# Memory attention of the sample sequences: keys of the next sequence turned and scored ahead of the output of this one

## The edit

TensorE, VectorE and ScalarE each get a `begin(b)`, the part of a sequence up to its exponentials, and a `sequence(b)`, the rest. On TensorE and ScalarE `begin` of the next sequence goes ahead of the rest of this one; on VectorE it goes between the normalising of `pr` and the copy to `pT`. The turning of the keys now waits for the `pT` copy of two sequences before in place of one before, and is followed by the wait for the exponentials of the sequence before. The loads of the first two sequences are issued ahead of the load loop, the first without the wait for the outputs of the tile before; the later loads keep their wait for `o_ready` of two sequences before, and the buffers keep their number.

```diff
--- before.py
+++ after.py
@@ -1654,6 +1654,15 @@
             step(at(eng, NT + 1), False, False, True, True)
             step(at(eng, NT + 2), False, False, False, True)
 
+        def sequences(eng, step):
+
+            with eng.Fori(0, DEC_B // 2 - 1) as it:
+                pair = Pair(eng, it)
+                for k in range(2):
+                    step(Turn(pair, k), False)
+            step(at(eng, DEC_B - 2), False)
+            step(at(eng, DEC_B - 1), True)
+
         def is_sample(t):
             return isinstance(t.pair.it, int) and t.t == NT - 1
 
@@ -1692,15 +1701,21 @@
             sp.dma_start(cat[0:SAMPLE, 0, AW:D], OB[NT - 1][0:SAMPLE]).then_inc(in_loaded[0], 16)
             sp.dma_start(x_sb[0:SAMPLE, 0, :], x_sample.rearrange("b t d -> (b t) d")).then_inc(in_loaded[0], 16)
 
+            def cached(b):
+                for src, dst in ((cache_k, kv), (cache_v, vs)):
+                    sp.dma_start(dst[:, b.p, :, :], src[0][b.t].rearrange("(c p) h d -> p c (h d)", p=P)
+                                 ).then_inc(b_loaded[b.p], 16)
+
+            sp.wait_ge(mk_turned, 1)
+            cached(at(sp, 0))
             sp.wait_ge(ev["o_ready"], at(sp, NT - 2).now)
-            with sp.Fori(0, DEC_B // 2) as it:
+            cached(at(sp, 1))
+            with sp.Fori(1, DEC_B // 2) as it:
                 pair = Pair(sp, it)
                 for k in range(2):
                     b = Turn(pair, k)
                     sp.wait_ge(sq_ev["o_ready"], b.back2)
-                    for src, dst in ((cache_k, kv), (cache_v, vs)):
-                        sp.dma_start(dst[:, b.p, :, :], src[0][b.t].rearrange("(c p) h d -> p c (h d)", p=P)
-                                     ).then_inc(b_loaded[b.p], 16)
+                    cached(b)
             sp.wait_ge(spare_stored, 64)
 
         @block.gpsimd
@@ -1784,7 +1799,7 @@
                 if c:
                     if is_sample(t):
 
-                        def sequence(b):
+                        def begin(b):
                             act.wait_ge(sq_ev["k_turned"], b.now)
                             act.wait_ge(sq_ev["scored"], b.back1)
                             act.activation(kT[:, 0:2, :], t_ps[0][:, :].rearrange("p (h k) -> p h k", h=2), ACT.Copy)
@@ -1793,7 +1808,12 @@
                             act.wait_ge(sq_ev["p_turned"], b.back1)
                             exps(SAMPLE, sq_ev["max_ready"], b.now).then_inc(sq_ev["exps_done"], 1)
 
-                        all_steps(act, DEC_B, sequence)
+                        def sequence(b, last):
+                            if not last:
+                                begin(b.next)
+
+                        begin(at(act, 0))
+                        sequences(act, sequence)
                     else:
                         act.wait_ge(ev["p_turned"], t.back1)
                         exps(P, ev["max_ready"], t.now).then_inc(ev["exps_done"], 1)
@@ -1896,9 +1916,11 @@
                                             across(gain[:, 4 * j:4 * j + 4], P), ALU.mult)
                 return ins
 
-            def sequence(b):
+            def begin(b):
+                maxima(SAMPLE, sq_ev["scored"], b.now, sq_ev["p_ready"], b.back1).then_inc(sq_ev["max_ready"], 1)
+
+            def sequence(b, last):
                 n = SAMPLE
-                maxima(n, sq_ev["scored"], b.now, sq_ev["p_ready"], b.back1).then_inc(sq_ev["max_ready"], 1)
                 dve.wait_ge(sq_ev["exps_done"], b.now)
                 dve.reciprocal(sst[0:n, 3, :], sst[0:n, 2, :])
                 dve.drain()
@@ -1972,7 +1996,8 @@
                 if c:
                     t = s.prev.prev
                     if is_sample(t):
-                        all_steps(dve, DEC_B, sequence)
+                        begin(at(dve, 0))
+                        sequences(dve, sequence)
                     else:
                         dve.wait_ge(ev["exps_done"], t.now)
                         dve.reciprocal(sst[:, 3, :], sst[:, 2, :])
@@ -2049,13 +2074,17 @@
                                         start=(k == 0), stop=(k == n - 1))
                 return ins
 
-            def sequence(b):
+            def begin(b):
                 pe.wait_ge(b_loaded[b.p], b.dma2)
-                pe.wait_ge(sq_ev["pT_ready"], b.back1)
+                pe.wait_ge(sq_ev["pT_ready"], b.back2)
                 turn_k(b.p).then_inc(sq_ev["k_turned"], 1)
+                pe.wait_ge(sq_ev["exps_done"], b.back1)
                 pe.wait_ge(sq_ev["kT_ready"], b.now)
-                pe.wait_ge(sq_ev["exps_done"], b.back1)
                 scores(SAMPLE).then_inc(sq_ev["scored"], 1)
+
+            def sequence(b, last):
+                if not last:
+                    begin(b.next)
                 pe.wait_ge(consts, 1)
                 pe.wait_ge(sq_ev["p_ready"], b.now)
                 turn_p(SAMPLE).then_inc(sq_ev["p_turned"], 1)
@@ -2128,7 +2157,8 @@
                         pe.wait_ge(ev["lg_taken"], t.back1)
 
                         pe.matmul(m_ps[:, :], zeros[:, 0:P], zeros[:, :], start=True, stop=True, skip_group_check=True)
-                        all_steps(pe, DEC_B, sequence)
+                        begin(at(pe, 0))
+                        sequences(pe, sequence)
                         pe.wait_ge(sq_ev["o_ready"], at(pe, DEC_B - 1).now)
                         pe.sem_inc(ev["o_ready"], 1)
                     pe.wait_ge(ev["oT_ready"], t.now)
```

## The program it belongs to

```python
def memory_and_moe(h, mk, mv, p):
    hn = rmsnorm(h, p['norm2'])
    q = rmsnorm((hn @ p['mem_w_q']).reshape(*lead, MEM_HEADS, MEM_HEAD_DIM), p['mem_q_g'])
    s = jnp.einsum('blhd,bmhd->bhlm', q, mk, ...) * (MEM_HEAD_DIM ** -0.5)
    pr = jax.nn.softmax(s, axis=-1)
    o = jnp.einsum('bhlm,bmhd->blhd', pr, mv.astype(jnp.float32)).astype(h.dtype)
    h = h + o.reshape(*lead, MEM_WIDTH) @ p['mem_w_o']
    return h + moe(rmsnorm(h, p['norm3']), p)
...
xs = memory_and_moe(h, cache_mem_k[l], cache_mem_v[l], p)   # xs: the eight sample sequences, 8 x 8 tokens
```

## Where the time went without the edit

| | |
|---|---|
| time, median of three runs | 10913.88 us |
| profiled execution: its own time / its span | 10862.07 us / 10860.4 us |
| TensorE matmul busy, whole span | 9702.2 us (89%) |
| VectorE busy / ScalarE busy, whole span | 7327.7 us (67%) / 4545.8 us (42%) |
| the eight sequences, about 4745 to 4890 us | TensorE busy 83.66 us, VectorE 30.16 us, ScalarE 24.92 us of 145 us |
| granted TensorE clock there, as a share of 2.4 GHz | 0.56 |
| granted clock in the tiles before (3360 to 4650 us) | 0.98 |
| DMA in the eight sequences, mean | 44 GB/s, 12% of the DMA engines |

### Profiler output for the unedited kernel

How to read it: one execution, slowest core, us unless ns; L and a number is a source line. 1 busy time by engine, 2 the same in 40 slices (tenths; PEclk the granted TensorE clock), 3 DMA queues, 4 the chain that set the end, 5 groups by cost and what they waited for, 6 DMA issues and landing times.

```text
span 10860.4 us, 145497 instructions
## 1 busy us (share of the span) xinstructions
PE 9702.2 (89%) x42008; PEld 6977.9 (64%) x42009; DVE 7327.7 (67%) x10517; ACT 4545.8 (42%) x6779; POOL 1678.2 (15%) x1269
## 2 busy tenths in 40 slices
PE   6989989986576999965999999999999999999992
PEld 5768868875433555543777777777777777777771
DVE  4444556656623565536888888888888888888882
ACT  1223345551110111110555555555555555555551
POOL 0100000001000000000222222222222222222223
PEclk9999989987788999977999999999999999999996
DMA  7321133333323111111233333333343333333332
GB/s 278 119 79 74 70 112 94 101 97 99 119 98 114 64 65 66 57 47 63 80 114 112 120 114 100 114 97 118 97 133 101 113 131 96 118 114 100 114 97 56
DMA packets 289949, 1100.78 MB, mean 101 GB/s; under 512 B 46915, under 2 KB 57270, under 8 KB 249942
## 3 DMA queue, kind: packets, MB, share of 16 engines
q1 hardware_dynamic: 181574, 756.91, 19.5%
q0 software_dynamic: 54432, 196.01, 7.9%
q10 hardware_dynamic: 53872, 147.02, 3.7%
HBM read 2721.93 MB, written 288.92 MB: 277 GB/s over the span
## 4 chain that ended last, share of the span: by engine, by line
PE 43%; DMA 3%; issue 3%; POOLq 3%; DVE 0%; POOL 0%; PEldq 0%; DVEq 0%; ACT 0%
PE ex_yps L2685 15%; PE ex_hps L2685 15%; PE ex_hps L2697 11%; DMA ex_xg<-x_rows,ex_idx 3%; PE ex_tps L2673 2%; POOLq L2486 1%; POOLq L2474 1%; DVE ex_y L2631 0%; POOLq L2484 0%; POOL ex_idx L2473 0%; POOL ex_to L2482 0%; POOL out L2487 0%; POOLq L2482 0%; DMA ex_gt<-slot_gates 0%; POOLq L2473 0%
## 5 line engine op out<-in xcount | busy, mean ns | idle before, releaser
L2591 DVE TENSOR_TENSOR ex_w_lo<-ex_w,ex_w_hi 128x1024 fp32r<-128x1024 f32 x1500 | 1741.2, 1216 | 45.1 <-issue 21.3
L2530 ACT ACTIVATE ex_w_hi<-ex_w 128x1024 fp32r<-128x1024 f32 x1500 | 1505.9, 1054 | 206.4 <-PE ex_hps L2685 192.5
L2697 PE MATMUL ex_hps<-ex_w,ex_xT 128*128 128x512 f32 x3600 | 1571.0, 593 | 2.2 <-ACT ex_xT_hi L2544 1.6
L2598 DVE TENSOR_TENSOR ex_w_lo<-ex_w,ex_w_hi 128x1024 fp32r<-128x1024 f32 x1192 | 1447.6, 1224 | 141.1 <-ACT ex_w_hi L2538 30.7
L2538 ACT ACTIVATE ex_w_hi<-ex_w 128x1024 fp32r<-128x1024 f32 x1192 | 1266.4, 1062 | 356.5 <-PE ex_hps L2685 270.6
L2697 PEld LDWEIGHTS ex_hps<-ex_w,ex_xT 128*128 128x128 f32 x3600 | 683.4, 190 | 805.1 <-issue 791.8
L2685 PE MATMUL ex_hps<-ex_w_hi,ex_xT_hi 128*128 128x512 f32 x3000 | 938.2, 394 | 0.0
L2685 PE MATMUL ex_hps<-ex_w_lo,ex_xT_hi 128*128 128x512 f32 x3000 | 924.6, 389 | 0.0
L2685 PE MATMUL ex_hps<-ex_w_hi,ex_xT_lo 128*128 128x512 f32 x3000 | 924.6, 389 | 0.0
L2564 ACT ACTIVATE ex_hb<-ex_glu 128x1024 f32<-128x1024 f32 x150 | 175.8, 1172 | 1380.2 <-DVE ex_glu L2635 1380.2
L2685 PE MATMUL ex_yps<-ex_w_hi,ex_aT_hi 128*128 128x512 f32 x2384 | 752.2, 397 | 0.0
(11 more groups left out here) (429 smaller groups left out, 15681.0 us busy)
## 6 DMA issues: line engine op xcount, KB each, us to landing
ex_w<-in_exp_w SPq DMA_DIRECT2D x1296, 1024.0 KB
ex_w<-in_exp_w SPq DMA_DIRECT2D x1288, 512.0 KB
ex_b<-in_exp_b SPq DMA_DIRECT2D x162, 1024.0 KB
ex_b<-in_exp_b SPq DMA_DIRECT2D x161, 512.0 KB
dl_qkv<-z_rows SPq DMA_DIRECT2D x96, 512.0 KB
p_x<-in_x_prompt SPq DMA_DIRECT2D x64, 512.0 KB
out<-in_cache_swa_k SPq DMA_DIRECT2D x8, 4080.0 KB
out<-in_cache_swa_v SPq DMA_DIRECT2D x8, 4080.0 KB
```

Source lines behind the costliest of these rows:

```text
L2530: act.activation(w_hi[:, u % RING, :], unit1(u), ACT.Copy).then_inc(u1_hi, 1)
L2591: dve.tensor_tensor(w_lo[:, u % RING, :], unit1(u), w_hi[:, u % RING, :], ALU.subtract).then_inc(u1_lo, 1)
L2598: dve.tensor_tensor(w_lo[:, (U1 + k) % RING, :], w2_sb[:, k, :], w_hi[:, (U1 + k) % RING, :], ALU.subtract).then_inc(u2_lo, 1)
L2697: ins = pe.matmul(h_ps[:, c * 512:(c + 1) * 512], xT[:, k, :], w1_sb[:, k, c * 512:(c + 1) * 512], start=(k == 0), stop=False, skip_group_ ...
```

## A guess before measuring

A chain round the engines was taken to bound the sample loop: first output end 4767.2, six rounds to 4870.4, end 4875.8 against 4887.2, 11 us less, say 10. Predicted 10904 us, range 10885 to 10924.

## Timing with the edit

New time over old: 0.9951, so close to no change.

| | before | after |
|---|---|---|
| median of five runs each, taken in turn | 10908.2 us (10889.23 to 10926.64) | 10856.09 us (10835.9 to 10871.67) |
| ratio after / before, 95% interval | | 0.9951 (0.9933 to 0.9969) |
| profiled execution: its own time / its span | 10862.07 / 10860.4 us | 10851.82 / 10850.2 us |
| TensorE matmul / VectorE / ScalarE busy | 9702.2 / 7327.7 / 4545.8 us | 9725.7 / 7334.1 / 4545.3 us |
| granted clock, mean over the span | 0.944 | 0.941 |

The changed kernel is 52 us faster by the medians, 34 to 73 us by the interval. The two profiled executions differ by only 10 us, because the profiled one of before happened to be quick in stages ahead of the change.

The account below looks back on a forecast made before the run.

Parts of the forecast that it names:

- A round of the loop: Sample loop: 5.07 us of softmax work leaves the chain, a load of about 5.0 us enters; round stays 17.2 us.
- The ends of the loop: Sample loop's ends: first output 3.1 us later, last sequence 5.4 us in place of a round; 11 us less, say 10.
- The clock: Sample loop: granted clock, 0.56, should stay low as TensorE idles as much; a rise would gain up to 35 us more.
- only the loop over the eight sample sequences changes: Whole kernel: only the sample loop, about 142 us of the span, changes.

## Review

### Why the prediction was wrong: the loop came out as forecast, and three quarters of the gain came from behind it

**The time.** Forecast were 10904 us and no change beyond 0.2%; measured are 10856.09 us and a ratio of 0.9951 (0.9933 to 0.9969), below the stated range of 10885 to 10924. The main cause is that the change made VectorE's program longer, and the loops of VectorE that come later run faster where they now lie; the sample loop itself gave 12 of the 52 us. With the change undone and only VectorE's program made as long (the last two of the eight sequences written out behind its loop, and one drain), the kernel was faster too, at a ratio of 0.9972 (0.9954 to 0.999), though its sample loop took 142.7 us as ever. With TensorE's and ScalarE's programs made longer in the same way, it was 1.0007 (0.9989 to 1.0024), and with the early loads alone 1.0004.

**A round of the loop.** The step was that the exponentials, the normalising and the turning of the probabilities (5.07 us) leave the chain and the load of the keys (about 5.0 us) comes into it, so that a round stays at 17.2 us. It held: TensorE waits 5.03 to 5.18 us for the load in every round of the steady state, and the rounds are 17.0 us on average, against 17.6 before (17.27 was the shortest round, the one that was read). That the load takes as long as what left the chain is a coincidence of this kernel. With the keys loaded as soon as their half of the buffer is free, and the values waited for later, this wait is gone and the loop takes 100.8 us in place of 130.6.

**The ends of the loop.** The step was a gain of 11 us, since the last sequence needs only 5.4 us behind the output before it. Measured are 142.9 us before and 130.6 after, 12.3 us. About 9 of them come from the ends: the first output is 3.0 us later, and the last sequence takes 5.6 us behind the output before it in place of 17.6. The other 3 come from the six rounds between, 17.0 us in place of 17.6: in every second one the outputs took 2.00 us in place of 3.68, at full clock.

**The clock.** It was said to stay low in the loop. On the mean it did: 0.56 before, 0.55 after. The further 35 us that a higher clock would give were not there.

**What failed** is the step "only the loop over the eight sample sequences changes": it put everything behind the loop at nothing. The sample loop's part of the source is all that changed, but not its part of the time. About 40 of the 52 us lie behind the loop, in two stages whose source is unchanged, and both changed with the length of VectorE's program.

First, the slot stage, which works out the places of the tokens in the experts' tiles. It has a VectorE loop of 33 turns with one counted instruction in it. The timelines show a turn of 0.96 us before and 0.75 us after:

```profile
4959.62 0.19 DVE L2241 TENSOR_TENSOR sl_base<-sl_base,sl_cnt  x1 [0.77 <-issue]
4960.58 0.19 DVE L2241 TENSOR_TENSOR sl_base<-sl_base,sl_cnt  x1 [0.77 <-issue]
```

```profile
4980.32 0.19 DVE L2271 TENSOR_TENSOR sl_base<-sl_base,sl_cnt  x1 [0.56 <-issue]
4981.08 0.19 DVE L2271 TENSOR_TENSOR sl_base<-sl_base,sl_cnt  x1 [0.56 <-issue]
```

The stage took 185.6 to 186.1 us in the four traces with VectorE's old program (the kernel before twice, with the early loads alone, with TensorE's and ScalarE's programs longer) and 177.4 to 178.9 us in the four with the longer one (the changed kernel twice, with keys and values loaded apart, and the kernel before with VectorE's program alone longer): 8 us.

Second, the expert stage, in which GpSimd gathers the tokens of a tile by an indirect DMA and TensorE multiplies them with the expert weights. Before, VectorE had an idle gap of 0.23 us ahead of the instruction that writes `ex_glu` in every other tile. The timeline of such a tile in the kernel before, followed to the tile behind it:

```profile
7544.19 0.18 POOL L2482 COPY ex_to<-ex_tbl 128x1 int32 x1 [20.79 <-DVE ex_y L2631]
7544.24 0.69 DVE L2635 TENSOR_SCALAR ex_glu<-ex_hb 128x1024 f32<-128x1024 f32 x1 [0.23 <-issue]
...
7549.08 1.63 POOL L2487 DMA_INDIRECT out<-ex_y,ex_to  x1 [0.83 <-issue]
7550.15 1.42 POOL L2473 COPY ex_idx<-ex_tbl 128x1 int32 x1
...
7559.67 1.85 POOL L2475 DMA_INDIRECT ex_xg<-x_rows,ex_idx  x1 [8.10 <-issue]
...
7569.10 1.09 PE L2673 MATMUL ex_tps<-ex_ident,ex_xg 128*128 128x128 f32 x8 [1.55 <-DMA ex_xg<-x_rows,ex_idx]
```

A tile of the same kernel before that has no gap:

```profile
7360.43 0.69 DVE L2635 TENSOR_SCALAR ex_glu<-ex_hb 128x1024 f32<-128x1024 f32 x1
7360.51 0.66 POOL L2482 COPY ex_to<-ex_tbl 128x1 int32 x1 [23.44 <-DVE ex_y L2631]
...
7368.31 1.35 POOL L2473 COPY ex_idx<-ex_tbl 128x1 int32 x1
...
7374.70 1.51 POOL L2475 DMA_INDIRECT ex_xg<-x_rows,ex_idx  x1 [5.03 <-issue]
...
7384.44 1.09 PE L2673 MATMUL ex_tps<-ex_ident,ex_xg 128*128 128x128 f32 x8 [0.65 <-DMA ex_xg<-x_rows,ex_idx]
```

And the tile that answers to the first one in the changed kernel:

```profile
7557.67 0.69 DVE L2665 TENSOR_SCALAR ex_glu<-ex_hb 128x1024 f32<-128x1024 f32 x1
7557.74 0.66 POOL L2512 COPY ex_to<-ex_tbl 128x1 int32 x1 [20.78 <-DVE ex_y L2661]
...
7563.81 2.28 POOL L2517 DMA_INDIRECT out<-ex_y,ex_to  x1 [0.83 <-issue]
7565.54 1.35 POOL L2503 COPY ex_idx<-ex_tbl 128x1 int32 x1
...
7572.38 1.10 POOL L2505 DMA_INDIRECT ex_xg<-x_rows,ex_idx  x1 [5.49 <-issue]
...
7581.43 1.09 PE L2703 MATMUL ex_tps<-ex_ident,ex_xg 128*128 128x128 f32 x8 [0.32 <-DMA ex_xg<-x_rows,ex_idx]
```

Without the gap VectorE is ahead of GpSimd, and GpSimd's small copy takes 0.66 us beside it in place of 0.18. The Trainium skill, Advanced Engine Details and Errata, VectorE Performance Modes, says that VectorE's second port into SBUF is shared with GpSimd, and that GpSimd's instructions and those of VectorE that use both ports block each other there; the 0.66 us agree, since the copy ends as `ex_glu` ends (7558.40 and 7558.36). What follows for the gather is seen, not explained. With the gap it starts 15.43 us behind `ex_glu` and lasts 1.85 us; in the changed kernel it starts 14.71 us behind and lasts 1.10, so it ends 1.5 us earlier, and TensorE, which reaches the gathered tokens some 8 us after that end, waits 0.32 us in place of 1.55. The tile without the gap in the kernel before behaves like the changed kernel: 14.27 us, and a wait of 0.65.

That holds in every trace. Among the tiles at which TensorE waits for the gather, those with the gap have it 15.0 to 16.0 us behind `ex_glu` and wait 1.4 to 3.4 us (17 such waits in each of the four traces with the old program); those without have it 13.8 to 15.1 us behind and wait 0.2 to 1.3 us. Over the stage these waits sum to 38.0 to 42.5 us with the old program of VectorE and to 13.4 to 15.2 us with the longer one, about 26 us less. With them go short stretches of halved clock, 17 to 24 us in all, that only the traces with the old program have (half of about 20 us, 10 us). That makes some 36 us.

Against this stand waits of 7 us, each with 3 to 5 us of lost clock behind it. There the gather starts 22.8 to 23.1 us behind `ex_glu`, and all 18 of them in the eight traces are at tiles without the gap: 6 of 55 waits at such tiles with the old program, 12 of 123 with the longer one. The longer program makes all tiles such tiles, and with it their number doubled, as far as so few can tell. The whole stage, these included, took 5736.9 us on average over the four traces with the old program and 5716.6 over the four with the longer one: 20 us less. Single traces scatter more than that (5724.7 to 5759.5 and 5697.6 to 5744.1 us), so the 20 us are an estimate.

**The sum.** 12 us in the loop, 8 in the slot stage and about 20 in the expert stage are 40 us, against 52 measured (34 to 73) and 36 in a second comparison of the same two kernels (0.9967, 13 to 60 us). For the kernel with VectorE's program alone made longer it is 28 us; measured are 30 (11 to 50). For the kernel with keys and values loaded apart it is 70 us, and 55 are measured (28 to 81). All three sums lie within the intervals, which are wide; with the 36 us that leave out the waits of 7 us, the last one would be 86 and lie outside.

**Why the place matters** is only in part seen. The Trainium skill, Runtime: NRT & Kernel Launch, Instruction fetch mechanics, says that an engine's instructions are brought in by fixed blocks over a DMA queue, and that a taken branch to a block not held costs such a fetch. The traces show that the slot stage's loop moved against such a load, and also that its turns do not each pay for one. The DMA view of the 33 turns in the kernel before (4942 to 4974 us) has a single packet, of an instruction queue:

```profile
DMA packets 1, 0.01 MB, mean 0 GB/s; under 512 B 0, under 2 KB 0, under 8 KB 0
q14 instruction: 1, 0.01, 0.1%
```

It moves 0.7 to 0.9 us after the first turn began in all four traces with the old program of VectorE, and 28 us ahead of that turn in all four with the longer one, where no packet at all moves during the 33 turns. In the expert stage no packet of an instruction queue moves from 5315 us to the last load of expert weights in any trace, with or without the gap. So in these traces the loop ran slower to its end where it began beside a load of code, but not by a fetch in each turn. What the 0.21 us are spent on stays open, and no run here placed a loop on purpose. Shown is that VectorE's longer program changes it, and that TensorE's and ScalarE's, or the sync engine's, in the one length tried of each, do not.

### What to carry to other kernels

A pipeline that takes work off a chain also brings forward what that work hid: here the load, issued when its buffer comes free, took the place of the softmax, and freeing the keys' buffer at the point where the keys are last read gave 30 us of the loop that the reordering alone did not (of the whole kernel 13 us by the medians, less than such runs can tell apart). When a measured difference exceeds what the changed stage shows, compare the stages of unchanged source in both traces, "issue" gaps of short loops first, and make a control that has only the new program length. Take more than one trace of each kernel before reading stages that share the chip with DMA: the same kernel's expert stage came out 35 us apart in two traces.

### What the runs showed of the hardware that I had not expected

- The same VectorE loop of one counted instruction took 0.96 or 0.75 us a turn, with the old and with the longer program of VectorE ahead of it.
- A gap of 0.23 us on VectorE, on no chain of its own, in 74 of 150 tiles, goes with waits of 1.4 to 3.4 us of TensorE for the next gather, at every one of the 68 places in four traces where it waits behind such a tile. Tiles without the gap wait 0.2 to 1.3 us, or, at one place in ten, 7 us.
- Time from start to mixing stage varied by 59 us in eight traces of kernels with the same source there (3324.1 to 3382.7 us), with the time at halved clock ahead of it between 646 us (in the earliest) and 783 us (in the latest).
- One packet of instruction queue q14 moved 0.7 to 0.9 us into the slot stage's loop where its turns took 0.96 us, and 28 us ahead of it where they took 0.75.
- A load of 1 MB (keys and values) was waited for 4.9 to 5.4 us from the end of the outputs in two traces of the changed kernel; in the round shown bytes flowed for 3.4 us of it.
